# Identity products whose results nobody reads, put ahead of waits of TensorE in a one-core decoder trunk

### Which function is being tuned?

```python
h = swiglu_half(x, ...)                                   # x + 0.5 * rmsnorm(SwiGLU(rmsnorm(x)))
u = rmsnorm(h, W['mix_pre'])
p = u @ W['w_in']
o_rwkv = rwkv_branch(...)                                 # linear recurrence, 8 heads of 64
q = (rmsnorm(c_q, W['mla_q_norm']) @ W['mla_w_qb'])       # latent attention, 8 heads
c_kv = rmsnorm(c_kv, W['mla_kv_norm']); k_pe = rope(k_pe, pos)
o_mem = mem_attend(q_mem, mem_k, mem_v) @ W['mem_w_o']    # 4 heads over 256 memory rows
g = jax.nn.sigmoid(gate_logits).reshape(B, T, N_BRANCH, D_MODEL)
merged = g[:, :, 0] * o_rwkv + g[:, :, 1] * o_mla + g[:, :, 2] * o_mem
h = h + rmsnorm(merged @ W['w_out'], W['mix_post'])
y = swiglu_half(h, ...)
```

### Which lines change?

One new function makes `n` products of the identity with itself, 128x128 by 128 columns, float32, into one bank of PSUM. It waits for nothing and raises no semaphore. It is called at seven places of TensorE's program, with 40, 40, 50, 20, 30, 18 and 26 products, 224 in all:

```diff
@@ rwkv_finish, TensorE
             dve_s.wait(pe, ("mult", RT - 1, 2))
             value.add_up(pe)
+            keep_busy(k, 3, 40)
             value.spread(pe)
+            keep_busy(k, 6, 40)
@@
+def keep_busy(k, bank, n):
+
+    for _ in range(n):
+        k.nc.tensor.matmul(k.ps[bank][:, 0:P], k.ident[:, :], k.ident[:, :], start=True, stop=True)
@@ Merge
     def on_pe(self, pe):
-        NB = self.NB
+        k, NB = self.k, self.NB
         self.pe_s.prime(pe)
+        keep_busy(k, 7, 50)
         pe.wait_ge(self.first_split.sem, 1)
@@ mla_prompt, TensorE
+            keep_busy(k, 0, 20)
             pe.wait_ge(landed.sem, 32)
             for g in G:
                 ins = nc.tensor.matmul(k.ps[3 + g][rope_rows, 0:TG], k.mla_perm[rope_rows, rope_rows], key[:, grp(g)],
                                        start=True, stop=True)
             pe_s.done(ins, "swap")
+            keep_busy(k, 0, 30)
             dve_s.wait(pe, "key")
@@ memory, TensorE
             def score(n):
                 h, j = divmod(n, NQ // 2)
                 if n < 2:
+                    if n == 0:
+                        keep_busy(k, 6, 18)
                     dve_s.wait(pe, ("q", 0))
@@
             def turn(n):
+                if n == 0:
+                    keep_busy(k, 6, 26)
                 dve_s.wait(pe, ("scaled", n))
```

### What does the profiler show before the change?

How to read it: one execution, slowest core, us unless ns; L and a number is a source line. 1 busy time by engine, 2 the same in 40 slices (tenths; PEclk the granted TensorE clock), 3 DMA queues, 4 the chain that set the end, 5 groups by cost and what they waited for, 6 DMA issues and landing times. The chain is left out here.

```text
span 3399.8 us, 61720 instructions
## 1 busy us (share of the span) xinstructions
PE 3191.2 (94%) x25432; PEld 2958.2 (87%) x25432; DVE 1634.2 (48%) x2870; ACT 941.6 (28%) x1694; POOL 297.9 (9%) x330
## 2 busy tenths in 40 slices
PE   7999999997999999969898979999997999999997
PEld 7999999997899989928676568888797999999997
DVE  4544454446545545566553543232226454445445
ACT  5212221214112222244654341111134221222112
POOL 0000000004001122240002000000014000000003
PEclk8999999997999999978998989999998999999998
DMA  6111111103422120001015641111033111111102
GB/s 190 37 49 49 49 37 49 49 0 112 141 81 69 53 80 4 17 22 47 12 41 155 215 159 47 38 45 46 25 100 112 50 37 49 49 49 37 49 13 100
DMA packets 259808, 218.28 MB, mean 64 GB/s; under 512 B 44050, under 2 KB 237371, under 8 KB 258996
## 3 DMA queue, kind: packets, MB, share of 16 engines
q1 hardware_dynamic: 254772, 196.34, 18.7%
q0 software_dynamic: 3824, 19.47, 1.7%
q10 hardware_dynamic: 1040, 0.00, 0.0%
HBM read 179.81 MB, written 35.96 MB: 63 GB/s over the span
## 5 line engine op out<-in xcount | busy, mean ns | idle before, releaser
L1435 PE MATMUL banks<-XR,wR 128*128 128x344 f32 x6336 | 1004.1, 320 | 12.7 <-DVE XR L1668 7.9
L1435 PEld LDWEIGHTS banks<-XR,wR 128*128 128x128 f32 x6336 | 1000.0, 189 | 13.5 <-issue 10.0
L1435 PE MATMUL banks<-hidR,wR 128*128 128x344 f32 x3168 | 515.6, 323 | 6.2 <-DVE tiles L1567 6.2
L1435 PEld LDWEIGHTS banks<-hidR,wR 128*128 128x128 f32 x3168 | 505.2, 190 | 11.4 <-DVE tiles L1567 11.4
L1063 PE MATMUL banks<-XR,gateR 128*128 128x344 f32 x2304 | 398.0, 330 | 15.3 <-DVE gateR L2775 8.5
L1063 PEld LDWEIGHTS banks<-XR,gateR 128*128 128x128 f32 x2304 | 371.1, 190 | 30.7 <-issue 8.9
L1567 DVE TENSOR_TENSOR tiles<-tiles,banks 128x344 f32<-128x344 f32 x528 | 264.3, 511 | 192.5 <-PE banks L1435 191.6
L1520 ACT ACTIVATE sq<-sq 128x344 f32<-128x344 f32 x132 | 65.1, 493 | 1005.5 <-DVE sq L1547 1005.5
L1063 PE MATMUL banks<-XR,pR 128*128 128x344 f32 (+1 forms) x1944 | 317.6, 325 | 8.1 <-DVE XR L1668 4.4
L1063 PEld LDWEIGHTS banks<-XR,pR 128*128 128x128 f32 (+1 forms) x1944 | 311.6, 191 | 15.0 <-issue 10.8
L1547 DVE TENSOR_TENSOR sq<-banks,shared 128x344 f32<-128x344 f32 x132 | 68.2, 516 | 418.1 <-PE banks L1435 418.1
(11 more groups left out here) (423 smaller groups left out, 3420.6 us busy)
## 6 DMA issues: line engine op xcount, KB each, us to landing
wraw<-in_ffn_down SPq DMA_DIRECT2D x22, 1024.0 KB, 4.8
wraw<-in_ffn_gate SPq DMA_DIRECT2D x43, 512.0 KB, 3.7
wraw<-in_ffn_up SPq DMA_DIRECT2D x43, 512.0 KB, 4.8
praw<-in_w_in SPq DMA_DIRECT2D x26, 512.0 KB, 4.4
tiles<-h_spill SPq DMA_DIRECT2D x9, 1376.0 KB, 9.8
tiles<-in_cache_mla SPq DMA_DIRECT2D x64, 144.0 KB, 3.0
tiles<-in_cache_mla POOLq DMA_DIRECT2D x64, 144.0 KB, 3.0
h_spill<-tiles SPq DMA_DIRECT2D x6, 1376.0 KB, 6.3
```

The source lines that it names most:

```text
L1435: ins = self.k.nc.tensor.matmul(out, wgt[:, a, cols], x(b)[:, grp(g)], start=first and n == 0, stop=last and n == 2)
```

### What were the times without the change?

| what | value |
|---|---|
| median of 3 runs (lowest to highest) | 3401.68 us (3401.45 to 3403.37) |
| the profiled execution's own time | 3401.44 us |
| its span, first to last instruction | 3399.8 us |
| mean granted clock of TensorE | 0.964 |
| instructions on record | 61720 |
| busy share: TensorE, its weight loads, VectorE, ScalarE, GpSimd | 94%, 87%, 48%, 28%, 9% |

### Faster or slower?

Run time stayed within half a per cent, up by 0.41%.

The changed kernel takes 3415.07 us (median of 7 runs, 3412.91 to 3417.45) against 3401.45 us before (7 runs, 3399.83 to 3403.37): +13.6 us, a ratio of 1.0041 with a 95% interval of 1.003 to 1.0053. Its profiled execution took 3416.94 us with a span of 3415.3 us; before it was 3401.44 and 3399.8.

What follows compares the result with a forecast made beforehand. TensorE, its matmuls busy for 94% of the span, was taken to bound the kernel; 10.6 + 3.0 + 0.5 + 3.0 = +17.1 us on 3401.44 gave 3418 (3406 to 3427).

Steps and rivals of the forecast that it cites:

- (d): Whole kernel: the forecast itself, slower by 11 to 23 us; chance 0.79.
- One product costs 0.23 us: All added places: a float32 identity product takes 0.23 us, four times what the skill's figure gives.
- (a): Rival, all places: a product costs one record, 0.115 us, groups mostly fit their waits, kernel faster at 3395; chance 0.09.
- Group 1: Latent norms, 40 products ahead of the value norm's spread: 11.0 us, 9 products at the lower clock level.
- Group 2: Latent norms, 40 products behind the value norm's spread: TensorE finishes last, so the stage ends 10.6 us later.
- Groups 3 and 4: Prompt attention's opening, 20 and 30 products: query products start 3.0 us later, clock falls in row transposes, nothing returns.
- Groups 5 and 6: Memory, 18 and 26 products: first turn 2.0 us late, 1.5 come back, net +0.5.
- Group 7: Merge, 50 products ahead of the gate weights: 4.5 us late, 1.6 come back, +3.0 taken.
- (b): Rival, whole kernel: later waits absorb TensorE's lateness and the norms' stage end is not held up; some 3404; chance 0.07.
- (c): Rival, all places: the mostly zero identity does not count as work, clock stays down; near 3460; chance 0.05.

Runs made afterwards that it cites:

- e9: Changed kernel with 80 instead of 40 products behind the value norm's spread, at the stage's end; +27.0 us against the kernel before.
- e4: Changed kernel with the same counts, each product made as a TensorE transpose of the identity; -2.1 us against the kernel before.
- e8: e3 plus two products ahead of each of the last seven row transposes, 14 in all; 3394.44 against 3401.23 us before.
- e2: Kernel before with only the 40 products behind the value norm's spread, at the stage's end; +6.9 us against before.
- e3: Changed kernel with all seven groups sized to their waits (15, 14, 29, 10, 16, 10, 24 products); -3.5 us against before.
- e6: Kernel before with only the 18 and 26 products in memory; -1.1 us against before.
- e10: Kernel before with only the fitting counts of memory (10 and 24) and merge (29); -5.0 us against before.
- e7: Kernel before with only the 50 products ahead of merge's first gate weights; +4.7 us against before.

### Why was the prediction right, and where its sizes were off?

The forecast (d) held: slower, 3415.07 us where 3418 was predicted. Step by step:

- **One product costs 0.23 us.** Two records each at 0.115; the 80 of e9 measure 0.227 (18.13/80). This step decided the sign, since rival (a) rested on half of it, and e4 shows what half of it gives.
- **Group 1, 11.0 us.** Measured 10.10 (1511.58 to 1521.68). At 0.227 and 0.433 us that is some 5 products at the lower level, not 9: (10.10 - 9.08)/(0.433 - 0.227). In e9 the same 40 were 0.9 us longer, so this term moves from one execution to the next.
- **Group 2 and the border, +10.6 us.** The mechanism held as written, with TensorE last and the barrier behind it; the term was too large. It measured +9.5, and the first group's 0.9 us is most of the difference.
- **Groups 3 and 4, +3.0 us.** By the stage's own count the swap starts 2.16 us late (predicted 2.2), the row transposes 3.22 (3.4), and the query products 2.84 (3.0). That the clock would fall again in the row transposes and nothing come back at the queries was right: it fell near 1551, having shown the pattern at 1689. From the first query product to the keys' product it took 65.42 us, which lies within the 64.85 to 66.26 us of the kernels without an edit there. e8 shows that the clock need not fall.
- **Groups 5 and 6, +0.5 us.** Measured -0.3. From the laying out, the first turn comes 1.65 us late (predicted 2.0), and the steps to the third take 2.82 and 2.86 us instead of 4.11 and 3.56: 2.0 come back, where 1.5 were counted.
- **Group 7, +3.0 us.** Measured +2.3: the first gate product 4.0 us late (predicted 4.5), 1.8 back (1.6). It starts 3.85 us behind VectorE's split, a little under the 4 to 5 that were named as a sign.

Every term but that of the product's price was a little too dear: 17.1 us foreseen, 14.3 in the stretches. That the median came to +13.6, so near to them, is in part luck, since unedited stretches move by 1 to 2 us either way.

Of the rivals, (a) falls with the record count, (b) with stretch A of e2 and e9, and (c) with the two windows in which nearly nothing but identity products runs, at 1.00. Rival (a) also had a step of its own wrong, the 1.8 us that the faster swap gives back: VectorE's wait for a load takes them, in e3, e4 and e8 alike. Where the prediction cited the Trainium skill (TensorE: Matmul & The Clock Gate, "Wait — 56ns, not 53.3ns?"), its 55.6 ns for 128 columns would have made 40 products 2.2 us, an estimate; the trace has 9.20.

What the prediction quotes from the Trainium skill (TensorE: Matmul & The Clock Gate, Part 4: PE-mode transpose), that the upper level does not engage for a transpose, is contradicted by e4: a window with nothing but such transposes and the spread stood at 1.00. What I drew from it for the change, that products ahead of the row transposes warm nothing lasting, came true, but not by that rule. In e3 the clock stood at 1.00 when the transposes began, and was lost after TensorE had been busy for 1.24 of 3.30 us; in e8, with those same transposes and 28 more records between them, it stayed. With e4 this points to the gaps. It is argued and not shown in full, since the 28 records are products, and so change both the gaps and the kind of work; transposes in the same gaps were not run. Nor are long gaps the whole of it: the other fall in e3, at 1526.4, came behind 2.5 us with TensorE busy for 2.45, and its cause stays open. The row that seemed to agree (0.50 through nine rows of transposes) shows only that these, busy for 7.85 of 8.90 us, did not raise the clock, not that transposes can't.

### What carries over to other kernels?

Work inserted to keep a clock up is real work with a price: take it from a row of the same type and shape, count its records, and give each wait no more than it is long. At the end of a stage behind which all engines meet, the only room is what TensorE is ahead of the last engine, here 3.1 us: 14 products fitted in it, and of the last 40 of e9 each lengthened the stage by its full 0.22 us. And look at the stretch between the filler and the work it is for: where that has gaps, the clock can be gone before the reward comes. The 90 products ahead of the row transposes brought the query products nothing that shows; 40 ahead and 14 in the gaps brought them 1.2 to 2.6 us. And before you book such a reward, see whether the next engine waits for something else, as VectorE did behind the swap.

### What was not expected of the hardware?

- A transpose and a product, both float32 and 128x128 by 128 columns of the identity, cost 0.115 and 0.23 us, one record and two. The clock came up under both.
- TensorE's first added product of a stage has 0.8 to 1.4 us of idle time ahead of it, with the sequencer as releaser ("0.80 <-PEq", "1.40 <-PEq" in the rows above), though it waits for no semaphore of the stage. That is the border itself: the product starts 0.04 us behind GpSimd's first operation in attention (1532.43), and 0.21 us behind the first load in merge (2028.18).
- How long the clock stays down under the first query products differs between executions of kernels that are the same there: 5.7 us before, 2.6 to 2.7 in e6 and e10. One profile of each kernel is too few to price a clock term of 1 to 2 us.
- In e3 and e8 the swap's load landed some 1.2 us later behind the stage's opening than before (3.8 and 3.6 us against 2.5), which goes with the +0.6 in stretch B. Whether this follows from the edit or is chance was not settled; nor was why e7 and e9 lose 2 to 3 us more by the median than in their stretches, or e6 gains a little (their intervals hold the sums of their stretches).
